# One-hot look-up of an expert's slots in a mixture-of-experts layer: float32 operands replaced by the rounded float format, the gate weight held in two columns

## The chip, the core and the metric

The kernel runs on one core of a Trainium2 chip. A time is the device time of one execution in microseconds. The kernel before took 1482.64 us, the median of three runs from 1482.58 to 1485.44. The profile is of a separate execution.

## The reference

One decoder layer on 512 tokens of width 1024: a mixer (a state-space scan beside sliding-window attention), then a mixture of experts, then a norm. The change touches the experts alone, which compute

```
logits = xt @ w_router + b_router
top_val, top_idx = lax.top_k(logits, 4)          # of 32 experts
gate = softmax(top_val)
# tokens sorted by expert, each expert's list padded to blocks of 128 rows
hid = clamped_swiglu(xb @ w1[e] + b1[e])         # 1024 -> 2 x 1024
ys  = (hid @ w2[e] + b2[e]) * row_gate           # 1024 -> 1024
out = segment_sum(ys, row_tok)                   # back to the tokens
```

so every expert needs, for each of its 128 slots (rows), the number of the token in it and that token's gate weight.

## The kernel before

The first 276 us of the span hold the mixer, the output projection and the router. From there on the 32 experts follow one another. An expert has 12 chunks of weights of 1 MB, each a tile of 128 x 2048 float32. SyncE loads them into a ring of 12 slots (line 626, as soon as VectorE is done with what the slot held), ScalarE writes the rounded high part `w_hi` of a chunk (L586), VectorE the rest `w_lo` (L595), and TensorE multiplies with both (`products`): eight matmuls with `w_hi` (L1027 and L1028), four with `w_lo` (L1033), each of 512 columns. `w_hi` and `w_lo` have three buffers each, and a chunk's matmuls release them by the semaphore `chunk_used`. All these operands have the type fp32r, the rounded float format.

The slots are looked up with a one-hot matrix. `pos` holds each token's place in an expert's list. `slot_masks` (VectorE, L822) compares it with the numbers 0 to 127, for each of four groups of 128 tokens, and so makes `onehot`, 4 x 128 x 128. `slots` (TensorE, L1053) multiplies `onehot` with `slot_rhs`, whose four columns per expert are the token's number, its gate weight, a one and a zero, and sums over the four groups into four columns of PSUM bank 7. `slot_scalars` (VectorE, L832 to L838) reads these: `slot_token`, `slot_gate` (scaled by 1/ALPHA), `valid`, and `slot_row`, the row to add the result to. GpSimd gathers the tokens' rows by `slot_token` (L662) and scatters the results by `slot_row` (L671). TensorE turns the gathered rows (L1064) and the hidden layer (L1072) with 128-column transposes.

The order on each engine is written out by hand. The look-up for expert e+2 stands in expert e's iteration: the masks between two `w_lo` chunks, the four matmuls between the seventh and the eighth chunk (j = 6 and 7 of `iteration`), the scalars after the `w_lo` of the ninth. So 30 of the 32 look-ups stand inside iterations. Those of the experts 0 and 1 stand ahead of all (`a_pass`), together with the sums of gates and `b2` (`constants`, L1121 and L907) that are added to `h`.

`slot_rhs` is filled once: GpSimd writes the ones, the zeros and the token numbers early (L1275 to L1278), VectorE copies the gates in (L506) at the end of `router_dve`, and then makes `pos` (L508, L510). `step` there makes VectorE wait for its own last instruction, `mark` doesn't.

Of the kernel before, what the change touches and what calls it, by code (L numbers as in the profile page):

```python
# [19 lines left out]
F32 = mybir.dt.float32  # L20
F32R = mybir.dt.float32r
U32 = mybir.dt.uint32
ALU = mybir.AluOpType
ACT = mybir.ActivationFunctionType
AX = mybir.AxisListType

P = 128
T = 512
TT = T // P
# [6 lines left out]
E = 32  # L36
# [25 lines left out]
ALPHA = 1.702  # L62
# [54 lines left out]
def build(nc, stream, x, w_dt, vectors, consts, rel_bias, norm_ffn_g, norm_final_g, w_router,  # L117
          b1, b2, out):
    _, where = shape_constants()


# [7 lines left out]
    def at(name, shape, dtype, offset):  # L129
        return nc.alloc_sbuf_tensor_at(name, shape, dtype, offset=base + offset)  # L130
# [11 lines left out]
    off = SMALL  # L142
    main_w = sum(where[n][1] for n in MAIN_CONSTS)
    vec_w = sum(w for _, w in VECTORS)
    main = at("main", [P, main_w], F32, off); off += (4 * main_w + 31) // 32 * 32
    vec = at("vec", [P, vec_w], F32, off); off += (4 * vec_w + 31) // 32 * 32
    slot_rhs = at("slot_rhs", [P, TT, E, 4], F32, off); off += 16 * TT * E
    pos = at("pos", [P, TT, E], F32, off); off += 4 * TT * E
    smalls_end = off
    assert off <= A, (off, A)  # L150
# [25 lines left out]
    off = B + 48160  # L176
# [38 lines left out]
    off = TMP + 28672  # L215

    def small(name, cols, dtype=F32):
        nonlocal off
        t = at(name, [P, cols], dtype, off)
        off += (4 * cols + 31) // 32 * 32  # L220
        return t
# [24 lines left out]
    R = B + 32768  # L246
    ffn_g = at("ffn_g", [P, D], F32, R)
    wr = at("wr", [P, DK, E], F32, R + 4096)
    off = R + 5120
# [21 lines left out]
    sig = at("sig", [P, T], F32, R + 4096)  # L271
    hid_hi = [at(f"hid_hi{i}", [P, 4, P], F32R, R + 6144 + 2048 * i) for i in range(2)]
    hid_lo = [at(f"hid_lo{i}", [P, 4, P], F32R, R + 10240 + 2048 * i) for i in range(2)]
    onehot = at("onehot", [P, TT, P], F32, R + 14464)
    sel = [at(f"sel{i}", [P, P], F32R, R + 16512 + 512 * i) for i in range(2)]
    off = R + 17536
    slot_gate = small("slot_gate", E)
# [5 lines left out]
    off = smalls_end  # L283
# [5 lines left out]
    off = A + 83456  # L289
# [17 lines left out]
    bank = [psum[:, i, :] for i in range(8)]  # L307

    with ExitStack() as ctx:
        def sem(name):  # L310
# [52 lines left out]
        rhs_filled, count_made, b2_ps, acc_made, b1_hi_done, b1_lo_done, h_rms = map(  # L363
            sem, ("rhs_filled", "count_made", "b2_ps", "acc_made", "b1_hi_done", "b1_lo_done", "h_rms"))
# [7 lines left out]
        hid_t_ps, hid_hi_made, hid_lo_made, scattered, slot_parts = map(  # L372
            sem, ("hid_t_ps", "hid_hi_made", "hid_lo_made", "scattered", "slot_parts"))
# [71 lines left out]
        def router_dve(dve, mark, step, steps):  # L445
            V = nc.vector
# [3 lines left out]
            def tokens(first, last):  # L450
                for t in range(first, last):
                    V.scalar_tensor_tensor(u2[t][:, :], h[:, t, :], rms2[:, t:t + 1], ffn_g[:, :],
                                           ALU.mult, ALU.mult).then_inc(u_made, 1)
# [45 lines left out]
            gates3 = gates[:, :].rearrange("p (t i e) -> p t i e", t=TT, i=3)  # L499
# [2 lines left out]
            V.tensor_copy(gates3[:, :, 1:3, :], gates3[:, :, 0:1, :].to_broadcast([P, TT, 2, E])  # L502
                          ).then_inc(gates_made, 1)
            tokens(2, TT)
            dve.wait_ge(rhs_filled, 4)
            mark(V.tensor_copy(slot_rhs[:, :, :, 1], gates3[:, :, 0, :]))  # L506
            dve.wait_ge(pos_ps, 1)
            step(V.scalar_tensor_tensor(pos[:, :, :].rearrange("p t e -> p (t e)"),  # L508
                                        bank[5][:, 0:TT * E], 1.0, mask[:, :], ALU.add, ALU.mult))
# [61 lines left out]
        Y0, HT, XT = 4, 6, 7  # L571
# [238 lines left out]
        def moe_dve(dve):  # L810
            V = nc.vector
            f = lambda a: a.bitcast(F32)

            def low(j, g):
                slot, _, parts = chunk_slot(j)
                low_of(dve, slot, g * PER_EXPERT + (IT + j + 1), parts)
# [13 lines left out]
            def slot_scalars(e, g):  # L830
                dve.wait_ge(slot_ps, g + 1)
                V.tensor_copy(slot_token[:, bass.ds(e, 1)], bank[XT][:, 0:1]).then_inc(slot_parts, 1)  # L832
                V.tensor_scalar(slot_gate[:, bass.ds(e, 1)], bank[XT][:, 1:2], 1.0 / ALPHA, None,
                                ALU.mult).then_inc(slot_parts, 1)
                V.tensor_scalar(valid[:, :], bank[XT][:, 2:3], -1.0, 1.0, ALU.mult, ALU.add
                                ).then_inc(slot_parts, 1)
                dve.wait_ge(slot_parts, g * 3 + 3)
                V.scalar_tensor_tensor(slot_row[:, bass.ds(e, 1)], const["trash"], valid[:, 0:1],  # L838
                                       bank[XT][:, 0:1], ALU.mult, ALU.add).then_inc(slot_info, 1)
# [27 lines left out]
            def iteration(e, g, par, last, far):  # L867
# [20 lines left out]
                if not last:  # L888
                    low(8, g)
                    if far:  # L890
                        slot_scalars(e + 2, g + 2)
                    low(9, g)
                    hid_part(g, 1)
                    low(10, g)
                    low(11, g)
                    clamp(g + 1, 0, g * PER_EXPERT + (IT + 10))
                    low(12, g)
                    hidden(g + 1, 0)
                    low(13, g)
                    low(14, g)  # L900
# [16 lines left out]
            def a_pass(base, first):  # L917
                for e in range(2):
                    slot_masks(e, base + e)
                    if first and e == 0:  # L920
                        dve.wait_ge(gates_hi_made, 1)
                        V.tensor_tensor(gates_hl[E:2 * E, :], bank[6][E:2 * E, :],
                                        f(gates_hl[E:2 * E, :]), ALU.subtract).then_inc(gates_t_made, 1)
                        dve.wait_ge(b2_hi_done, 1)
                        V.tensor_tensor(b2_hl[2 * E:3 * E, :], b2_sb[2 * E:3 * E, :],
                                        f(b2_hl[2 * E:3 * E, :]), ALU.subtract
                                        ).then_inc(b2_lo_done, 1)
                    if first and e == 1:
                        constants(0)
                    slot_scalars(e, base + e)  # L930
# [339 lines left out]
        @block.gpsimd  # L1270
        def _(pool):
            nc.gpsimd.memset(conv_in[:, :, 0:4], 0.0).then_inc(pads_made, 1)
            nc.gpsimd.memset(k_t[:, 0:P], 0.0).then_inc(pads_made, 1)
            nc.gpsimd.memset(v_tok[:, 0, :], 0.0).then_inc(pads_made, 1)
            nc.gpsimd.memset(slot_rhs[:, :, :, 2], 1.0).then_inc(rhs_filled, 1)  # L1275
            nc.gpsimd.memset(slot_rhs[:, :, :, 3], 0.0).then_inc(rhs_filled, 1)
            pool.wait_ge(const_loaded, 80)
            nc.gpsimd.tensor_copy(slot_rhs[:, :, :, 0], const["tokens"].rearrange("p (t o) -> p t o", o=1)  # L1278
                                  .to_broadcast([P, TT, E])).then_inc(rhs_filled, 1)
            nc.gpsimd.memset(power[:, :], -0.5).then_inc(rhs_filled, 1)  # L1280

            def inverse_root(made, c, col, done):
                pool.wait_ge(made, c + 1)
                nc.gpsimd.tensor_tensor(rms[:, col:col + 1], rms[:, col:col + 1], power[:, 0:1],
                                        ALU.pow).then_inc(done, 1)

            pool.wait_ge(rhs_filled, 4)
            for c in range(TT):
                inverse_root(amean_made, c, TT + c, arms_made)
            pool.wait_ge(cum_exp, 3)  # L1290
            for c in range(TT):
                pool.wait_ge(tok_made, 2 * c + 1)
                if c:
                    pool.wait_ge(y_ps, c)
                xt = x_toks[c % 2][:, :].rearrange("p (h d) -> p h d", h=HEADS)

                def per_head(a):
                    return a.rearrange("p (h o) -> p h o", o=1).to_broadcast([P, HEADS, HD])

                o3 = lambda a: a[:, :].rearrange("p (h d) -> p h d", h=HEADS)  # L1300
                nc.gpsimd.tensor_tensor(o3(xdt), xt, per_head(dt[:, 8 * c:8 * c + 8]), ALU.mult
                                        ).then_inc(xs_made, 1)
                pool.wait_ge(xs_made, 3 * c + 1)
                nc.gpsimd.tensor_tensor(o3(xdd), o3(xdt), per_head(dend[:, 8 * c:8 * c + 8]),
                                        ALU.mult).then_inc(xs_made, 1)
                if c:
                    pool.wait_ge(y_read, c)
                nc.gpsimd.tensor_tensor(o3(xskip), xt, per_head(v["d_skip"]), ALU.mult
                                        ).then_inc(xs_made, 1)
                if c:  # L1310
                    inverse_root(mean_made, c - 1, c - 1, rms_made)
            inverse_root(mean_made, TT - 1, TT - 1, rms_made)
            moe_pool(pool)
# [194 lines left out]
        def _(dve):  # L1508
# [271 lines left out]
            add(14)  # L1780
            add(15)
            router_dve(dve, mark, step, steps)
            moe_dve(dve)

# [344 lines left out]
```

## Time and profile before

| | value |
|---|---|
| median of three runs | 1482.64 us |
| profiled execution | 1484.34 us |
| its span | 1482.4 us |
| TensorE matmuls, busy | 1427.7 us, 96% |
| VectorE, busy | 1233.7 us, 83% |
| ScalarE, busy | 994.9 us, 67% |
| GpSimd, busy | 157.7 us, 11% |
| DMA, over the span | 315 GB/s |
| mean granted clock of TensorE | 0.98 |

PE stands for TensorE's matmuls, PEld for its weight loads, DVE for VectorE, ACT for ScalarE, POOL for GpSimd, SP for SyncE. L1053 is line 1053 of the kernel. A shape `128x512 fp32r<-128x512 f32` is partitions by elements, written from read; the loads and matmuls show f32 for rounded operands too. In a timeline the first number is the start, the second how long the piece took. A matmul is pipelined, so its duration is longer than the distance to the next one's start; the distance is what it costs.

### The profile page before, as it was taken

To read this page: it belongs to the slowest core of one execution; us is meant where nothing else is said; L and a number is where in the kernel's file an instruction comes from. 1 tells how busy PE (TensorE), PEld (TensorE's weight loads), DVE (VectorE), ACT (ScalarE), POOL (GpSimd) and SP (SyncE) were. 2 spreads that over 40 slices of the span, in tenths; PEclk is the share of its full clock that TensorE was granted. 3 is DMA by queue.
4 is the path that set the end of the run, shared out by engine and by line. 5 is a ranking of instruction groups with operands and counts; after the bars stand their busy time and mean duration, and the time that the engine had idled before them with its cause. 6 is when DMAs were issued, how large, how long until landed. Compare 5 with 4: busy or idle time off the path is not lost.

```text
span 1482.4 us, 20758 instructions
## 1 busy us (share of the span) xinstructions
PE 1427.7 (96%) x6878; PEld 1178.9 (80%) x6878; DVE 1233.7 (83%) x1267; ACT 994.9 (67%) x935; POOL 157.7 (11%) x100
## 2 busy tenths in 40 slices
PE   6999898699999999999999999999999999999996
PEld 4778787578888888888888888888888888888884
DVE  5486354789999999999999999999999999999896
ACT  5445644177777777777777777777777777777773
POOL 0000120001111111111111111111111111111101
PEclk9999998599999999999999999999999999999998
DMA  7311304699999999999999999999999999999954
GB/s 303 112 57 58 128 29 175 202 377 377 371 376 378 372 373 367 372 378 374 371 369 377 368 376 371 375 374 373 371 374 374 370 377 367 376 373 373 372 202 144
DMA packets 73734, 467.28 MB, mean 315 GB/s; under 512 B 9173, under 2 KB 10750, under 8 KB 23006
## 3 DMA queue, kind: packets, MB, share of 16 engines
q1 hardware_dynamic: 64622, 433.75, 76.1%
q0 software_dynamic: 9072, 33.03, 8.4%
q8 instruction: 21, 0.34, 0.1%
q14 instruction: 19, 0.16, 0.0%
HBM read 443.67 MB, written 23.08 MB: 315 GB/s over the span
## 4 chain that ended last, share of the span: by engine, by line
PE 91%; DVE 3%; ACT 3%; issue 1%; DMA 1%; POOL 0%; SPq 0%; DVEq 0%; ACTq 0%; POOLq 0%
PE psum L1027 24%; PE psum L1028 23%; PE psum L1033 23%; PE psum L1042 2%; PE psum L1064 2%; PE psum L1802 2%; PE psum L1072 2%; PE psum L1804 2%; PE psum L1803 2%; PE psum L1053 2%; PE psum L1792 1%; PE psum L1794 1%; PE psum L1793 1%; PE psum L1915 1%; PE psum L1889 1%
## 5 line engine op out<-in xcount | busy, mean ns | idle before, releaser
L595 DVE TENSOR_TENSOR w_lo<-ring,w_hi 128x2048 fp32r<-128x2048 f32 x384 | 876.2, 2289 | 99.2 <-ACT w_hi L586 98.8
L586 ACT ACTIVATE w_hi<-ring 128x2048 fp32r<-128x2048 f32 x384 | 735.5, 1916 | 146.8 <-PE psum L1033 146.8
L1027 PE MATMUL psum<-w_hi,xe_hi 128*128 128x512 f32 x1024 | 410.7, 401 | 4.3 <-issue 4.3
L1028 PE MATMUL psum<-w_hi,xe_lo 128*128 128x512 f32 x1024 | 402.0, 393 | 0.0
L1033 PE MATMUL psum<-w_lo,xe_hi 128*128 128x512 f32 x1024 | 276.0, 392 | 0.2 <-DVE w_lo L595 0.2
L1027 PEld LDWEIGHTS psum<-w_hi,xe_hi 128*128 128x128 f32 x1024 | 193.1, 189 | 45.0 <-issue 5.1
L1033 PEld LDWEIGHTS psum<-w_lo,xe_hi 128*128 128x128 f32 x1024 | 192.7, 188 | 42.5 <-DVE w_lo L595 0.6
L1028 PEld LDWEIGHTS psum<-w_hi,xe_lo 128*128 128x128 f32 x1024 | 193.3, 189 | 39.2
L1027 PE MATMUL psum<-w_hi,hid_hi 128*128 128x512 f32 x512 | 205.9, 402 | 1.4 <-DVE hid_lo L863 1.4
L1028 PE MATMUL psum<-w_hi,hid_lo 128*128 128x512 f32 x512 | 200.1, 391 | 0.0
L662 POOL DMA_INDIRECT xe<-u_dram,slot_token x32 | 74.1, 2314 | 599.4 <-DVE slot_row L838 580.7
L1033 PE MATMUL psum<-w_lo,hid_hi 128*128 128x512 f32 x512 | 137.3, 390 | 0.0
L1033 PEld LDWEIGHTS psum<-w_lo,hid_hi 128*128 128x128 f32 x512 | 96.1, 188 | 20.6
L1027 PEld LDWEIGHTS psum<-w_hi,hid_hi 128*128 128x128 f32 x512 | 96.3, 188 | 20.2 <-DVE hid_lo L863 1.6
L1028 PEld LDWEIGHTS psum<-w_hi,hid_lo 128*128 128x128 f32 x512 | 96.4, 188 | 18.3
L671 POOL DMA_INDIRECT acc_dram<-y_sb,slot_row x31 | 56.8, 1831 | 456.3 <-ACT y_sb L738 456.3
L730 ACT ACTIVATE hid_hi<-psum 128x512 fp32r<-128x512 f32 x64 | 38.3, 599 | 99.0 <-PE psum L1072 99.0
L719 ACT ACTIVATE xe_hi<-psum 128x512 fp32r<-128x512 f32 x64 | 38.4, 599 | 77.1 <-PE psum L1064 77.1
L1802 PE MATMUL psum<-xg_hi,w_hi 128*128 128x512 f32 x112 | 46.1, 411 | 14.2 <-DVE w_lo L1529 14.2
L863 DVE TENSOR_TENSOR hid_lo<-psum,hid_hi 128x512 fp32r<-128x512 f32 x64 | 44.0, 687 | 9.9 <-ACT hid_hi L730 9.9
L852 DVE TENSOR_SCALAR lin<-psum 128x512 f32<-128x512 f32 x64 | 43.6, 681 | 1.7 <-PE psum L1033 1.7
L858 DVE SCALAR_TENSOR_TENSOR lin<-sig,lin 128x512 f32<-128x512 f32 x64 | 43.7, 683 | 0.9 <-ACT sig L726 0.9
(267 smaller groups left out, 1375.4 us busy)
## 6 DMA issues: line engine op xcount, KB each, us to landing
ring<-stream SPq DMA_DIRECT2D x399, 1024.0 KB, 7.3
acc_dram<-h SPq DMA_DIRECT2D x5, 512.0 KB, 10.3
h<-x SPq DMA_DIRECT2D x1, 2048.0 KB, 7.6
u_dram<-u SPq DMA_DIRECT2D x4, 512.0 KB, 5.6
fin<-acc_dram SPq DMA_DIRECT2D x4, 512.0 KB, 6.6
y<-fin SPq DMA_DIRECT2D x4, 512.0 KB, 2.6
bias_flipped<-band_dram SPq DMA_DIRECT2D x1, 1024.0 KB
b_raw<-b SPq DMA_DIRECT2D x4, 256.0 KB, 7.2
```

The lines of the kernel that those rows point to most:

```text
L586: nc.scalar.activation(w_hi[parts][:, :], ring[ringslot][:, :], ACT.Copy).then_inc(hi_done, 1)
L595: nc.vector.tensor_tensor(w_lo[parts][:, :], ring[ringslot][:, :], w_hi[parts][:, :].bitcast(F32), ALU.subtract).then_inc(lo_done, 1)
L662: G.indirect_dma_start(out=xe[e % 2][:, :], out_offset=None, in_=u_dram[:, :], in_offset=bass.IndirectOffsetOnAxis(ap=slot_token[:, e:e + ...
L671: G.indirect_dma_start(out=acc_dram[:, :], out_offset=bass.IndirectOffsetOnAxis(ap=slot_row[:, e:e + 1], axis=0), in_=y_sb[e % 2][:, :], i ...
L719: A_(xe_hi[par][:, 4 * i:4 * i + 4, :].rearrange("p k s -> p (k s)"), bank[at], ACT.Copy).then_inc(xt_hi_made, 1)
L852: V.tensor_scalar(lin[:, :], bank[LINEAR[half]], 1.0 + LIMIT, 1.0 - LIMIT, ALU.min, ALU.max).then_inc(lin_made, 1)
L858: V.scalar_tensor_tensor(lin[:, :], sig[:, :], GLU_TOP, lin[:, :], ALU.min, ALU.mult).then_inc(hid_made, 1)
L863: V.tensor_tensor(hid_lo[half][:, :, :].rearrange("p f s -> p (f s)"), bank[HT], f(hid_hi[half][:, :, :].rearrange("p f s -> p (f s)")), A ...
L1027: MM(outs[n], xh[:, k0 + i, :], wh[:, i, cols], start=(first and i == 0), stop=False)
L1028: MM(outs[n], xl[:, k0 + i, :], wh[:, i, cols], start=False, stop=False)
L1033: ins = MM(outs[n], xh[:, k0 + i, :], wl[:, i, cols], start=False, stop=(last and i == 1))
L1802: MM(dst, w3h[:, k, cols], xg_hi[:, k, :], start=(k == 0), stop=False)
```

## The change

The tiles `onehot` and `slot_rhs` take the type fp32r in place of float32, so that the products of L1053 are made in the rounded format; a float32 matmul is two passes in the trace (256 matmul records for 128 instructions). The rounded format does not hold a float32 number in full, so the gate weight, already scaled by 1/ALPHA, is put in two columns: its rounded value in column 1, the rest in column 3, which held the zero. For the filling VectorE has two instructions instead of one, and GpSimd a memset less. `slot_scalars` adds the two columns with a reduction where it scaled one column. The token's number (up to 511) and the one are exact in the format. Nothing else is changed.

```diff
-    slot_rhs = at("slot_rhs", [P, TT, E, 4], F32, off); off += 16 * TT * E
+    slot_rhs = at("slot_rhs", [P, TT, E, 4], F32R, off); off += 16 * TT * E
-    onehot = at("onehot", [P, TT, P], F32, R + 14464)
+    onehot = at("onehot", [P, TT, P], F32R, R + 14464)
@@ router_dve
-            dve.wait_ge(rhs_filled, 4)
-            mark(V.tensor_copy(slot_rhs[:, :, :, 1], gates3[:, :, 0, :]))
+            dve.wait_ge(rhs_filled, 3)
+            step(V.tensor_scalar(slot_rhs[:, :, :, 1], gates3[:, :, 0, :], 1.0 / ALPHA, None,
+                                 ALU.mult))
+            mark(V.scalar_tensor_tensor(slot_rhs[:, :, :, 3], gates3[:, :, 0, :], 1.0 / ALPHA,
+                                        slot_rhs[:, :, :, 1].bitcast(F32), ALU.mult, ALU.subtract))
@@ slot_scalars
-                V.tensor_scalar(slot_gate[:, bass.ds(e, 1)], bank[XT][:, 1:2], 1.0 / ALPHA, None,
-                                ALU.mult).then_inc(slot_parts, 1)
+                V.tensor_reduce(slot_gate[:, bass.ds(e, 1)], bank[XT][:, 1:4:2], AX.X, ALU.add
+                                ).then_inc(slot_parts, 1)
@@ GpSimd
-            nc.gpsimd.memset(slot_rhs[:, :, :, 2], 1.0).then_inc(rhs_filled, 1)
-            nc.gpsimd.memset(slot_rhs[:, :, :, 3], 0.0).then_inc(rhs_filled, 1)
+            nc.gpsimd.memset(slot_rhs[:, :, :, 2].bitcast(F32), 1.0).then_inc(rhs_filled, 1)
```

On VectorE, at the end of `router_dve` and the start of the experts, this stands in a row before:

```order
L502 COPY gates<-gates 128x4x64
L452 SCALAR_TENSOR_TENSOR u_2_146<-h,rms_165,ffn_g 128x1024
L452 SCALAR_TENSOR_TENSOR u_3_147<-h,rms_165,ffn_g 128x1024
L506 COPY slot_rhs<-gates 128x128
L508 SCALAR_TENSOR_TENSOR pos<-psum,mask 128x128
L510 TENSOR_SCALAR pos<-pos 128x128
```

and this now, with the lines of the changed kernel:

```order
L502 COPY gates<-gates 128x4x64
L452 SCALAR_TENSOR_TENSOR u_2_146<-h,rms_165,ffn_g 128x1024
L452 SCALAR_TENSOR_TENSOR u_3_147<-h,rms_165,ffn_g 128x1024
L506 TENSOR_SCALAR slot_rhs<-gates 128x128
L508 SCALAR_TENSOR_TENSOR slot_rhs<-gates,slot_rhs 128x128
L511 SCALAR_TENSOR_TENSOR pos<-psum,mask 128x128
L513 TENSOR_SCALAR pos<-pos 128x128
```

One instruction more stands ahead of `pos`. On TensorE, around a look-up in an iteration, the list reads the same in both kernels but for the line numbers; before it is

```order
L1033 MATMUL psum<-w_lo_66,xe_hi_173 128x512 x4
L1051 REGISTER_ALU
L1053 ISA
L1053 MATMUL psum<-slot_rhs,onehot 128x4
L1053 ISA
L1053 MATMUL psum<-slot_rhs,onehot 128x4
```

The two last rows stand four times in a row in all. ISA is an operation on a register that sets the matmul's address, since the expert is a loop variable.

## Rows read from the trace of the kernel before

**Rows 1.** Busy time by stretch, and for each the granted clock (PEclk).
```profile
core 0: us, PE busy (x) PEld busy (x) DVE busy (x) ACT busy (x) POOL busy (x), PEclk, DMA share, GB/s
276.00:303.00 27.00, 21.28 (x76) 17.33 (x77) 19.29 (x29) 6.32 (x5) 2.30 (x2) 0.64 0.69 233
306.00:1380.00 1074.00, 1073.52 (x5045) 887.08 (x5045) 976.40 (x853) 792.01 (x588) 122.45 (x58) 1.00 1.00 373
1467.00:1469.50 2.50, 2.50 (x7) 1.92 (x7) 1.15 (x1) 0.00 (x0) 0.00 (x0) 0.52 0.00 0
```
**Rows 2.** Waits of TensorE and ScalarE, 306 to 1380 us: total, times, longest.
```profile
PE psum L1033 <- DVE w_lo L595: 0.2, 1, 0.2
PE psum L1027 <- issue: 0.2, 1, 0.2
...
ACT w_hi L586 <- PE psum L1033: 126.9, 204, 1.3
```
**Rows 3.** Timeline of the matmuls around one look-up: start, duration.
```profile
765.80 0.95 PE L1053 MATMUL psum<-slot_rhs,onehot 128*128 x8
766.62 0.48 PE L1027 MATMUL psum<-w_hi,xe_hi 128*128 128x512 f32 x1
766.93 0.39 PE L1028 MATMUL psum<-w_hi,xe_lo 128*128 128x512 f32 x1
767.16 0.40 PE L1027 MATMUL psum<-w_hi,xe_hi 128*128 128x512 f32 x1
```
**Rows 4.** Timeline of the weight loads around the same look-up.
```profile
765.58 1.09 PEld L1053 LDWEIGHTS psum<-slot_rhs,onehot 128*128 128x128 f32 x8
766.59 0.19 PEld L1027 LDWEIGHTS psum<-w_hi,xe_hi 128*128 128x128 f32 x1
766.70 0.19 PEld L1028 LDWEIGHTS psum<-w_hi,xe_lo 128*128 128x128 f32 x1
```
**Rows 5.** Weight loads by line, 306 to 1380 us: count, busy us, mean ns.
```profile
L1027 PEld LDWEIGHTS psum<-w_hi,xe_hi 128*128 128x128 f32 x940 | 176.8, 188 | 37.0 <-issue 0.6 <-ACT w_hi L586 0.2
...
L1053 PEld LDWEIGHTS psum<-slot_rhs,onehot 128*128 128x128 f32 x232 | 30.4, 192 | 2.4
...
L1064 PEld LDWEIGHTS psum<-main,xe 128*128 128x128 f32 x236 | 29.1, 139 | 8.0 <-DVE xe_lo L843 0.5
```
**Rows 6.** VectorE by line: duration ns min/median/max, first and last start.
```profile
L822 DVE TENSOR_SCALAR onehot<-main,pos x128: 274/279/287, 275.5 to 1375.3; 128x128 f32<-128x128 f32 x128
...
L976 DVE TENSOR_SCALAR last_sel<-main,last_row x4: 277/279/286, 1463.4 to 1464.0; 128x128 fp32r<-128x128 f32 x4
...
L833 DVE TENSOR_SCALAR slot_gate<-psum x32: 145/147/150, 278.5 to 1389.5; 128x1 f32 x28, 128x1 f32<-128x1 f32 x4
...
L491 DVE TENSOR_REDUCE gsum<-gexp x1: 170/170/170, 269.6 to 269.6; 128x4 f32<-128x16 f32 x1
```
**Rows 7.** Timeline: the `w_lo` that TensorE reaches soonest, and its first use.
```profile
780.89 2.28 DVE L595 TENSOR_TENSOR w_lo<-ring,w_hi 128x2048 fp32r<-128x2048 f32 x1
...
785.90 0.62 PE L1033 MATMUL psum<-w_lo,xe_hi 128*128 128x512 f32 x2
```
**Rows 8.** Transfers, 400 to 1400 us: issue to landing; and SyncE's queue waiting.
```profile
ring<-stream SPq DMA_DIRECT2D x329, 1024.0 KB, 7.3
...
SPq L626 <- DVE w_lo L595: 798.9, 328, 3.8
```
**Rows 9.** Timeline where the experts begin.
```profile
274.65 0.27 DVE L506 COPY slot_rhs<-gates 128x128 f32<-128x128 f32 x1
274.79 0.28 DVE L508 SCALAR_TENSOR_TENSOR pos<-psum,mask 128x128 f32<-128x128 f32 x1
275.11 0.23 DVE L510 TENSOR_SCALAR pos<-pos 128x128 f32<-128x128 f32 x1
...
276.55 1.84 PE L1053 MATMUL psum<-slot_rhs,onehot 128*128 128x4 f32 x8 [3.06 <-DVE onehot L822]
277.15 1.22 DVE L925 TENSOR_TENSOR b_hl<-b_sb,b_hl 32x1024 fp32r<-32x1024 f32 x1
...
280.30 1.70 PE L1053 MATMUL psum<-slot_rhs,onehot 128*128 128x4 f32 x8
281.86 2.05 PE L1121 MATMUL psum<-b_hl,gates_hl 96*128 96x512 f32 x4
282.36 0.21 DVE L838 SCALAR_TENSOR_TENSOR slot_row<-main,valid,psum 128x1 uint32<-128x1 f32 x1
283.10 2.35 DVE L907 TENSOR_TENSOR h<-h,psum 128x1024 f32<-128x1024 f32 x2 [0.52 <-PE psum L1121]
```
**Rows 10.** Timeline in the tail.
```profile
1467.19 0.63 PE L1179 MATMUL psum<-last_hi,last_sel 128*128 128x512 f32 x1
1467.62 0.63 PE L1181 MATMUL psum<-last_lo,last_sel 128*128 128x512 f32 x1
```

More of the change, by code:

```diff
@@ L1285, in inverse_root @@
                                         ALU.pow).then_inc(done, 1)
-            pool.wait_ge(rhs_filled, 4)
+            pool.wait_ge(rhs_filled, 3)
             for c in range(TT):
```

## The prediction

> **What bounds the kernel now.** I read the busy times by stretch first [rows 1]. From 306 to 1380 us, the stage of the experts, TensorE is busy for 1073.52 of 1074 us at a granted clock of 1.00, VectorE for 976.40 (91%), ScalarE for 792 (74%). The waits say the same [rows 2]: TensorE waits 0.4 us in all, while ScalarE waits 126.9 us for TensorE to give a buffer free. So TensorE alone sets the time of this stage, and what is taken from its stream there comes off the end, as long as the others stay ahead once it runs faster. The timelines [rows 3, 4] then give the price of one look-up, the rest shows who could take TensorE's place.
>
> **The change part by part.**
>
> *The matmuls in the iterations.* A look-up is 8 passes now, two for each of four float32 matmuls. The first starts at 765.80, and the next chunk's first matmul at 766.62 [rows 3]: 0.82 us. What these passes cost is seen in the loads [rows 4]. From the first load at 765.58 to the load behind the block at 766.59 are 1.01 us for eight. The first of them stands beside the last 512-column matmul of the chunk before and takes that one's distance, 0.23 us (766.93 to 767.16 [rows 3]); the other seven take 0.78, so 0.111 us each. A matmul of four columns streams next to nothing, so the distance is that of the 128x128 weight load. With the rounded format each matmul is one pass, four loads go, and the open number is what a load of rounded weights costs.
>
> The trace has such loads. Behind the look-up stand two for the rounded `xe_hi` and `xe_lo`, at 766.59 and 766.70 [rows 4], 0.11 us apart, because the first isn't hidden by a long matmul. Their duration agrees: 188 ns for a rounded load, 192 for a float32 one of the look-up; only the transposes' loads show 139 [rows 5]. So a rounded load costs what a float32 load costs, 0.111 us, and a look-up gives back 4 x 0.111 = 0.446 us. What stands behind the block (0.31 us from the first to the second matmul [rows 3]) stays as it is.
>
> The bounds: at worst a rounded pass goes at the 0.227 us of the 512-column ones, four of them 0.91 us, and nothing is gained; at best the passes vanish behind others, and the 0.89 us of all eight are gained. I take 0.446, the row that is the same operation on the same shape.
>
> The Trainium skill ("TensorE: Matmul & The Clock Gate", section on the weight-path perf modes) says that a fast weight load, about twice as quick by its measurement, is on when 128 weights are loaded and the input type isn't FP32. If that took in the rounded format, the remaining four loads would shrink too. The trace speaks against it: the two rounded loads are 0.11 us apart like the float32 ones. By the rule the sum would be that of the first rival below, by the row it is 0.446 for a look-up.
>
> 30 look-ups stand in iterations: 30 x 0.446 = **13.4 us**.
>
> *Do the others keep ahead?* A period of one expert becomes 36.1 us instead of 36.6 (1074 us hold 29.4 of them). VectorE has 0.91 x 36.6 = 33.3 us of work in it, so 2.8 us remain. The `w_lo` that is reached soonest is done at 783.17 and first used at 785.90 [rows 7], 2.73 us later; the saving of one look-up, 0.45, does not eat that, and since the following `w_lo` are started by buffers that TensorE frees, they come earlier with it. ScalarE waits for TensorE and has more room. The transfers: a chunk lands 7.3 us after its issue, and SyncE's queue stands waiting for `w_lo` for 799 of 1000 us [rows 8]. A slot's turn is 36.6 us, so a chunk lies in the ring for some 29 us less VectorE's share before it is used. The DMA share of 1.00 [rows 1] is a warning, but with engines that couldn't keep up the landing would have grown to the length of the ring.
>
> *VectorE's edits in the iterations.* The masks are written in the rounded format: the same TENSOR_SCALAR with fp32r as its output takes 279 ns in the tail, as `onehot` does [rows 6], so nothing. The reduction in place of the scaling: 170 ns against 147 for the nearest one [rows 6], 0.02 us per expert, between 0 and 0.2, all beside TensorE. If that cover were gone, it would be 0.7 us over 32 experts.
>
> *GpSimd* loses a memset early in the kernel, beside the mixer: nothing.
>
> *Where the experts begin.* The clock is at half there (0.64 in the mean from 276 to 303 [rows 1]). One VectorE instruction more stands ahead of `pos`, with a wait for itself; `pos` L508 to L510 shows such a step, 274.79 to 275.11 [rows 9]: **+0.3 us**, bounds 0.2 and 0.5. Behind it the first look-up becomes shorter by four passes of 0.22, 0.9 us, but this opens nothing: VectorE is busy with L925 until 278.37 and reads the result only then. The second look-up (280.30) is on the path by way of the sums L1121: they start at 281.86, and VectorE waits 0.52 us for them, until 283.10 [rows 9]. With 0.3 more ahead and 0.9 less here they are ready at 282.5. VectorE itself, 0.3 later, is free at about 282.9 instead of 282.57. So it starts at 282.9 instead of 283.10: net **-0.2 us**, bounds -0.5 and +0.5 (the whole step late, with nothing made good). Counting the half-clock start, I put 0.1 to the gain.
>
> *The tail* moves as a whole. Its last matmuls ran at half clock, 0.43 us apart [rows 1, 10] where the full clock has 0.227. That fall comes 0 to 3 us earlier or later against the work when all before it is 13.5 us shorter; eight distances of 0.43 at full clock are 1.6 us less, as many more at half clock about as much more. I take 0 and keep 1.7 us to each side.
>
> Sum: 13.4 + 0.1 = 13.5 us. The profiled execution is 1484.34 us with a span of 1482.4, so 1.9 us lie outside; it becomes 1470.8, its span 1468.9. It was 1.7 us above the median of the runs, 1482.64, which becomes **1469.1 us**.
>
> **The rivals.**
>
> 1. *Rounded weights load faster where a load isn't hidden.* Then the four remaining loads go at half of 0.111: 30 x 4 x 0.055 = 6.7 us more, 1462.5 us. For it speaks only that no short rounded matmuls follow each other in this trace; against it the distance of 0.11 and the 188 ns [rows 4, 5]. 4%.
> 2. *The rounded passes are dearer than their loads.* Each matmul in the loop has a register operation ahead of it; if TensorE's sequencer isn't far enough ahead to hide four of them in 0.45 us, where now they have 0.89, a pass takes up to 0.2 and the gain is 2 to 10 us, say 1476.5. Against it: behind the block the next load follows at once. 5%.
> 3. *Transfers are the ceiling already.* The share of 1.00 at 373 GB/s [rows 1] is for it, 7.3 us to landing against it [rows 8]. Then TensorE would only wait where it computed, and the time stays at 1482.6. 3%.
> 4. *Slower.* TensorE, faster by 0.45 us, comes to a wait for `w_lo` once in an expert, and the granted clock drops in the middle of the stage as it did at the start of it, 0.64 from 276 to 303 [rows 1]. A stretch at half clock costs half its length, so it needs 27 us of it to eat 13.5. At 0.64 in the mean those 27 us were at half for 19.4 (0.36 / 0.5 of them) and so cost 9.7; two such drops cost 19.4: 1488.5. The point from which it decides is the margin of 2.73 us [rows 7], six times the saving. 2%.
>
> **How the numbers follow.** The forecast has 86%, the rivals 4, 5, 3 and 2. Its own range is the 1.7 us of the tail, 0.3 of the head, and 0.01 us on the price of a pass (120 passes, 1.2 us), together some 2.3 to each side: 1466.8 to 1471.4. The runs before have one 2.8 us above the others, so I take 1466.5 to 1471.7. Rivals 1, 2 and 3 lie outside with 12%. Faster by over 0.2% (3 us, what a measurement of this kernel can tell): the forecast and rivals 1 and 2, 0.95. Within 0.2%: rival 3, 0.03. Slower: rival 4, 0.02.
>
> **What would show it.** In the new profile the look-ups are 128 matmuls and 128 loads instead of 256. From the first look-up matmul to the next chunk's first are 0.37 us (0.82 less 0.446); 0.2 is rival 1, over 0.5 rival 2. The weight load keeps its 0.19 us. From 306 to 1380 us TensorE stays busy throughout with under 1 us of waits, and VectorE's share rises from 90.9% to about 92%; a wait of TensorE on a ring load would be rival 3, a PEclk under 1.00 in that stretch rival 4. The first matmul on expert 0 starts between 290.5 and 291.5 instead of at 290.99. I am wrong if one look-up gives back less than 0.35 or more than 0.55 us, or if TensorE waits anywhere for what it saved.

## The result and the profile after

The changed kernel takes 1473.25 us, the median of seven runs (1472.23 to 1478.53), beside 1482.64 (1480.51 to 1485.44) for the kernel before: ratio 0.9941, 95% interval 0.9925 to 0.9958. It is faster, by 9.4 us where 13.5 were forecast, and it lies above the forecast range (1466.5 to 1471.7). The profiled execution took 1473.15 us with a span of 1471.3.

The stage of the experts, the answer to [rows 1] (the kernel after; the columns are those of that group):

```profile
276.00:303.00 27.00, 21.07 (x76) 16.45 (x77) 18.68 (x27) 6.38 (x6) 2.29 (x2) 0.69 0.69 234
306.00:1370.00 1064.00, 1063.51 (x4944) 876.26 (x4943) 977.35 (x857) 794.80 (x590) 122.57 (x58) 1.00 1.00 378
```

TensorE is still busy for all of the stage but 0.49 us, at a granted clock of 1.00; its one wait for `w_lo` there is 0.2 us long, as before [rows 2]. VectorE has gone from 90.9% to 91.9%, and the transfers from 373 to 378 GB/s at the same share of 1.00: the share was no ceiling.

One look-up, matmuls and then loads, the answer to [rows 3, 4] (timeline of the kernel after, start and duration):

```profile
758.72 0.51 PE L1056 MATMUL psum<-slot_rhs,onehot 128*128 x4
759.09 0.47 PE L1030 MATMUL psum<-w_hi,xe_hi 128*128 128x512 f32 x1
759.40 0.39 PE L1031 MATMUL psum<-w_hi,xe_lo 128*128 128x512 f32 x1
...
758.49 0.65 PEld L1056 LDWEIGHTS psum<-slot_rhs,onehot 128*128 128x128 f32 x4
759.06 0.19 PEld L1030 LDWEIGHTS psum<-w_hi,xe_hi 128*128 128x128 f32 x1
```

From the first look-up matmul to the next chunk's first are 0.37 us, where it was 0.82. The saving is the 0.45 us of the forecast. From the first load to the one behind the block are 0.57 us, against 1.01.

The masks and the reduction, the answer to [rows 6] (the kernel after, by line, duration ns min/median/max):

```profile
L825 DVE TENSOR_SCALAR onehot<-main,pos x128: 274/279/283, 275.0 to 1360.6; 128x128 fp32r<-128x128 f32 x128
...
L836 DVE TENSOR_REDUCE slot_gate<-psum x32: 141/147/150, 277.9 to 1374.9; 128x2 f32 x28, 128x1 f32<-128x2 f32 x4
```

Both cost what the instructions before them cost, 279 and 147 ns.

The tail is where the two kernels part. The kernel before, around the end of the last expert (timeline; L1171, a float32 matmul of two passes, only marks that all before it is done):

```profile
1462.93 1.07 PE L1033 MATMUL psum<-w_lo,hid_hi 128*128 128x512 f32 x4
1464.16 0.39 PE L1171 MATMUL psum<-main 128*128 128x4 f32 x2 [0.16 <-issue]
1466.20 0.76 PE L1179 MATMUL psum<-last_hi,last_sel 128*128 128x512 f32 x1 [1.66 <-DVE last_lo L981]
```

and the kernel after, the same place:

```profile
1447.86 1.07 PE L1036 MATMUL psum<-w_lo,hid_hi 128*128 128x512 f32 x4
1449.49 0.27 PE L1174 MATMUL psum<-main 128*128 128x4 f32 x1 [0.56 <-issue]
1452.57 0.27 PE L1174 MATMUL psum<-main 128*128 128x4 f32 x1 [2.81 <-issue]
1454.50 0.76 PE L1182 MATMUL psum<-last_hi,last_sel 128*128 128x512 f32 x1 [1.66 <-DVE last_lo L984]
```

The two passes of one instruction stand 0.13 us apart in all (x2 in one row) before, and 3.08 us apart after; TensorE waits 2.81 us "for issue", that is for nothing that another engine does. From the last expert's last products (1462.93, 1447.86) to the first matmul of the tail (1466.20, 1454.50) are 3.27 us before and 6.64 after: 3.37 us lost.

Where the 11.1 us between the two spans come from:

| stretch | before | after | difference |
|---|---|---|---|
| start to VectorE's filling of `slot_rhs` (L506) | 274.65 | 273.62 | -1.03 |
| from there to expert 0's first product | 16.34 | 16.11 | -0.23 |
| from there to the last expert's last `w_lo` products | 1171.94 | 1158.13 | -13.81 |
| from there to the tail's first matmul | 3.27 | 6.64 | +3.37 |
| from there to the end | 16.2 | 16.8 | +0.6 |

The first row isn't the change's: L506 starts anywhere from 272.6 to 278.9 us in the eleven profiled executions of this document, of edited and unedited kernels alike. Of the third row, 13.4 us are the 30 look-ups. The other 0.5 us were gained before the first of them: at the start of expert 0 TensorE's products left the half clock (0.43 us from matmul to matmul, against 0.23) two to three matmuls sooner. In the last row, half clock lasted longer: from the first to the last of the tail's 16 matmuls are 6.17 us after and 5.02 before, because 12 of the distances are 0.43 us where 6 were. What follows them was 0.6 us shorter.

The marker and the code behind it are reached by a branch. TensorE skips the passes for experts with more than 128 tokens, which these inputs don't need. The branch itself, a compare and branch of TensorE's sequencer, is long in both kernels (by line, before and then after; min/median/max in ns):

```profile
L1165 PEldq COMPARE_BRANCH  x1: 3637/3637/3637, 1460.5 to 1460.5; - x1
```

```profile
L1168 PEldq COMPARE_BRANCH  x1: 4042/4042/4042, 1445.4 to 1445.4; - x1
```

And the instructions are themselves transferred. Queues by kind in the last 22 to 26 us, before and then after (packets, MB, share):

```profile
q8 instruction: 2, 0.03, 0.6%
q14 instruction: 3, 0.02, 0.3%
```

```profile
q8 instruction: 3, 0.05, 0.7%
q14 instruction: 3, 0.02, 0.3%
```

The kernel after fetches one block of 16 KB more (0.05 MB for three, 0.03 for two). Two theories came of this, and the runs below test them. **Theory A**: behind the branch the code comes in a block, and in the changed kernel the block ends right after the marker's first pass, so TensorE waits a second time for the next one; the change shifted the code because it took matmuls out of it. **Theory B**: the wait is chance, or comes of something else that differs. The Trainium skill ("Runtime: NRT & Kernel Launch", section on instruction fetch mechanics) says that instructions are refilled in blocks of 16 KiB, 256 of them, fetched in sequence, and that a taken branch to a place that isn't there yet stalls until its block has come. The 16 KB packets and the 3.6 and 4.0 us of the branch agree with it.

### The profile page after: what moved, and what is told of

The parts are those of the page before. It is cut to its first block, busy times and chain, and to the rows that moved or that the text cites. A ratio compares the mean times of both kernels' runs of the same rounds, so it can differ in the third digit from the quotient of the medians.

```text
span 1471.3 us, 20502 instructions
## 1 busy us (share of the span) xinstructions
PE 1411.3 (96%) x6750; PEld 1161.4 (79%) x6750; DVE 1231.2 (84%) x1268; ACT 995.2 (68%) x935; POOL 157.3 (11%) x99
## 4 chain that ended last, share of the span: by engine, by line
PE 91%; DVE 3%; ACT 2%; issue 2%; DMA 1%; POOL 0%; SPq 0%; DVEq 0%; ACTq 0%; POOLq 0%
PE psum L1030 24%; PE psum L1031 24%; PE psum L1036 24%; PE psum L1045 2%; PE psum L1067 2%; PE psum L1804 2%; PE psum L1075 2%; PE psum L1806 2%; PE psum L1805 2%; PE psum L1794 1%; PE psum L1796 1%; PE psum L1795 1%; PE psum L1056 1%; PE psum L1917 1%; PE psum L1891 1%
## 5 line engine op out<-in xcount | busy, mean ns | idle before, releaser
L1806 PE MATMUL psum<-xg_lo,w_hi 128*128 128x512 f32 x112 | 44.7, 399 | 0.0
L1805 PE MATMUL psum<-xg_hi,w_lo 128*128 128x512 f32 x112 | 44.6, 398 | 0.0
```

The source lines that it names most:

```text
L1805: MM(dst, w3l[:, k, cols], xg_hi[:, k, :], start=False, stop=False)
L1806: ins = MM(dst, w3h[:, k, cols], xg_lo[:, k, :], start=False, stop=(k == DK - 1))
```

## The experiments

Runs of one group shared one chip and the runs of the kernel before (median 1484.55 us for the first four, 1484.12 for the next four, 1483.60 for the last); each ratio is to these. In the code shown, `...` and missing lines are cuts.

### The code's length put back in part: `pad12`

```diff
             with pe.If(most[0] > P):
                 ...
+                for _ in range(12):
+                    MM(bank[XT][:, 0:TT], const["ones"], const["tokens"], start=True, stop=True)
```

> The changed kernel, with 12 float32 matmuls of four columns (two passes each, so 24 loads and 24 matmuls) put into TensorE's branch for experts with more than 128 tokens, which is not taken with these inputs. They are never executed; they only give TensorE's code ahead of the branch's end its old length, because the change took 24 passes out of it (6 look-ups written out, 4 passes each). Theory A (the missing gain of about 3.4 us is lost behind that branch: the code that follows it lies otherwise against what is fetched at once, and TensorE waits a second time, 2.81 us between the two passes of its first instruction there): the second wait goes, the two passes are 0.1 us apart again, the time falls by 2.8 to 3.4 us to about 1469.8 and the ratio to the kernel before is 0.991. Theory B (the granted clock in the tail and chance decide, the code's place does not): the wait of 2.8 us stays or comes and goes, the time stays at 1473.2 within 1 us. Theory C (the gain was over-estimated on the path): same as B, but with the passes 0.1 us apart in no run.

1470.27 us (1469.68 to 1471.33), ratio 0.9905 (0.9890 to 0.9921). The two passes are one row again, 0.13 us apart. Code that is never executed removes the wait, as theory A says. The time is 3 us under that of the changed kernel; that one ran on another chip, and the comparison on one chip stands further down. The count in the expectation, 24 passes, was wrong; the change took out 40, and this run stands 32 instructions short of the kernel before.

### The kernel before with shorter code: `before_short`

```diff
-                for t in range(TT):
+                groups = 1 if later(g) and base_of[0] else TT
+                for t in range(groups):
                     ins = MM(bank[XT][:, 0:4], onehot[:, t, :],
```

where `base_of[0]` is 1 in the branch that is not taken.

> The kernel before, with the look-ups in the branch that is not taken summing over one group of 128 tokens instead of four: 24 passes fewer in TensorE's code, none of them ever executed. TensorE's code thus has the length of the changed kernel's. Theory A: the second wait behind the branch appears here too (2.8 us or more between the two passes of the first matmul there), and the time rises by 2.8 to 3.4 us, ratio 1.002. Theory B and C: the time is that of the kernel before, ratio 1.000, passes 0.1 us apart.

1484.35 us, ratio 1.0001 (0.9991 to 1.0010), no second wait. Against theory A as I had put it, length alone. The recount that followed made it sharper: it is the place of the branch's end, and this kernel has it neither where the kernel before has it nor where the changed one does. (It is 54 instructions short, not 48, since six register operations went too.)

### Eight rounded passes: `double`

```diff
+                for n in range(2):
                     for t in range(TT):
-                    ins = MM(bank[XT][:, 0:4], onehot[:, t, :],
+                        ins = MM(bank[XT][:, 4 * n:4 * n + 4], onehot[:, t, :],
```

> The changed kernel, with each look-up made twice in the rounded format, the second time into four other columns that nothing reads: eight rounded passes where the kernel before has eight float32 ones. The price of a pass by itself: if a rounded pass costs its weight load of 0.111 us as a float32 one does, the distance from one look-up to the next is 36.587 us again (36.140 in the changed kernel, 4 x 0.111 more), and the whole time 1482 to 1483, ratio 1.000. If rounded passes ride along for less, it stays nearer 36.14. By theory A the code also has its old length, so the passes behind the branch are 0.1 us apart, and the distance to the changed kernel is not 13.4 but about 10 us (13.4 less 3.4). By theory B it is 13.4 above the changed kernel, 1486.

1484.10 us, ratio 0.9997 (0.9986 to 1.0008). The look-up is the one of before to the hundredth (timeline):

```profile
766.61 0.95 PE L1057 MATMUL psum<-slot_rhs,onehot 128*128 x8
767.43 0.47 PE L1030 MATMUL psum<-w_hi,xe_hi 128*128 128x512 f32 x1
```

0.82 us for eight, as in [rows 3], and the loads last 192 ns in the median:

```profile
L1057 PEld LDWEIGHTS psum<-slot_rhs,onehot x232: 187/192/193, 327.3 to 1352.6; 128*128 128x128 f32 x116
```

So a rounded pass costs what a float32 pass costs, 0.111 us, and the format by itself is worth nothing here; the number of passes is. Against `pad12` on the same chip it is 13.8 us slower, the whole forecast sum. It has the kernel before's code length, and no second wait.

### VectorE's edits alone: `vector_only`

```diff
-    slot_rhs = at("slot_rhs", [P, TT, E, 4], F32R, off); off += 16 * TT * E
+    slot_rhs = at("slot_rhs", [P, TT, E, 4], F32, off); off += 16 * TT * E
-    onehot = at("onehot", [P, TT, P], F32R, R + 14464)
+    onehot = at("onehot", [P, TT, P], F32, R + 14464)
```

(against the changed kernel)

> The edits on VectorE and GpSimd alone: the gate weight in two columns, the reduction, one memset less, but both tiles stay float32 and TensorE makes its eight passes. All theories: the distance between look-ups stays 36.587 us. Where the experts begin, one step of 0.3 to 0.5 us more stands ahead of pos, so the time is 0 to 0.5 us above the kernel before, ratio 1.000. By theory A TensorE's code has the length of before, so there is no second wait behind the branch.

1483.57 us, ratio 1.0004 (0.9991 to 1.0018). In its timeline the two fillings stand 0.31 us apart and `pos` follows after 0.30:

```profile
272.58 0.28 DVE L506 TENSOR_SCALAR slot_rhs<-gates 128x128 f32<-128x128 f32 x1
272.89 0.39 DVE L508 SCALAR_TENSOR_TENSOR slot_rhs<-gates,slot_rhs 128x128 f32<-128x128 f32 x1
273.19 0.28 DVE L511 SCALAR_TENSOR_TENSOR pos<-psum,mask 128x128 f32<-128x128 f32 x1
```

0.61 us from the first filling to `pos`, where [rows 9] have 0.14: 0.47 us more, too little to see in the time.

### Eighty instructions fewer in the kernel before, first try: `before_m80`

```diff
-                for k in range(4):
+                for k in range(2 if base_of[0] else 4):
                     ins = nc.tensor.transpose(bank[HT][:, P * k:P * k + P], lin[:, P * k:P * k + P],
```

(besides the edit of `before_short`)

> The kernel before, with 80 loads and matmuls fewer in TensorE's code for the branch that is not taken (its look-ups sum over one group instead of four, its transposes of the hidden layer turn two blocks instead of four); none of it is ever executed. The change itself took 80 out: ten look-ups stand in the code (two ahead of the experts, two in the first two iterations, two in the loop, four in the branch not taken), each with four loads and four matmuls fewer. My count of 24 passes for the runs before this was wrong: pad12 stands 32 instructions short of the kernel before, before_short 48, and neither shows the second wait. Theory A, mended (the place of the branch's end within a block of code that is fetched at once decides, not the length alone): at exactly 80 fewer the second wait appears, some 3 us between the two passes of the first matmul behind the branch, one more 16 KB instruction block is fetched in the tail, and the time rises by 2.8 to 3.4 us against the kernel before, ratio 1.002. Theory B (the wait of the changed kernel was chance, or comes of the rounded format): no second wait, ratio 1.000.

1485.05 us, ratio 1.0010 (0.9997 to 1.0022), passes 0.13 us apart, no second wait between them. As it stood, against theory A. The miss was again in the count: 86 instructions had gone, not 80, so by theory A the block ends eight instructions behind the branch instead of two. Its timeline has a short wait just there:

```profile
1468.76 0.39 PE L1175 MATMUL psum<-main 128*128 128x4 f32 x2
1470.80 0.60 PE L1183 MATMUL psum<-last_hi,last_sel 128*128 128x512 f32 x1 [1.66 <-DVE last_lo L981]
1471.84 0.58 PE L1185 MATMUL psum<-last_lo,last_sel 128*128 128x512 f32 x1 [0.44 <-issue]
```

Behind the branch the trace has two loads and two matmuls of the marker, a wait for a semaphore, a load and a matmul, and the next load at 1470.88: eight instructions. The ninth, the matmul of that load, comes at 1471.84, 1.04 us behind the matmul ahead of it, where it is 0.56 in the kernel before. No other kernel waits for issue at this place.

### The changed kernel, moved by 4 and by 80 instructions, and unmoved: `after_pad1`, `after_pad20`, `after_again`

The edit of `pad12`, with 1 and with 20 in place of 12; and no edit.

> The changed kernel with one float32 matmul (two loads, two matmuls) in TensorE's branch that is not taken. Theory A, mended: in the changed kernel only the first load and matmul behind the branch came with the first block; four instructions later the whole of the marker lies in the next block, so there is one wait and not two, and the time is that of pad12, 1470.3, 3 us under the changed kernel. Theory B: as the changed kernel, 1473 to 1474.

> The changed kernel with 20 float32 matmuls (80 loads and matmuls) in TensorE's branch that is not taken, so that its end lies exactly where the kernel before has it. Theory A: no second wait, 1470.3, the same as pad12. Theory B: 1473 to 1474.

> The changed kernel as it is, once more, beside the others on the same chip. Theory A: the wait of some 3 us between the two passes behind the branch is there again, in the same place, and the time is about 3 us above after_pad1 and after_pad20. Theory B: the wait is gone or elsewhere, and all three have the same time.

| kernel | median, us | range | ratio, 95% |
|---|---|---|---|
| after_pad1 | 1470.10 | 1469.66 to 1472.00 | 0.9913 (0.9899 to 0.9928) |
| after_pad20 | 1470.52 | 1469.25 to 1471.80 | 0.9914 (0.9901 to 0.9927) |
| after_again | 1474.84 | 1474.24 to 1475.59 | 0.9941 (0.9928 to 0.9954) |

The marker in `after_again`:

```profile
1451.47 0.27 PE L1174 MATMUL psum<-main 128*128 128x4 f32 x1
1454.76 0.27 PE L1174 MATMUL psum<-main 128*128 128x4 f32 x1 [3.02 <-issue]
```

and in `after_pad1`:

```profile
1450.50 0.39 PE L1176 MATMUL psum<-main 128*128 128x4 f32 x2 [0.41 <-issue]
1452.54 0.47 PE L1184 MATMUL psum<-last_hi,last_sel 128*128 128x512 f32 x1 [1.65 <-DVE last_lo L984]
```

The wait is there again in the kernel unmoved, and a single float32 matmul that is never executed removes it. The ranges don't touch: 4.3 to 4.7 us between the medians. `after_pad1` has the forecast gain (13.5 us are a ratio of 0.9909), and the three kernels with padding, `pad12` among them, can't be told apart by their intervals.

### Exactly eighty fewer: `before_m80x`

```diff
             with pe.If(most[0] > P):
                 ...
+                MM(bank[XT][:, 0:TT], const["ones"], const["tokens"], start=True, stop=True)
+                nc.tensor.transpose(bank[XT][:, 0:P], xe[0][:, 0:P], ident)
```

(added to `before_m80`)

> before_m80 was 86 instructions short of the kernel before, not 80: each matmul taken out of the two look-ups in the loop also took its register operation with it, six in all. This run puts six back into the branch that is not taken (a float32 matmul of two loads and two matmuls, a transpose of one each), so TensorE's code ahead of the branch's end is 80 instructions shorter than before, as in the changed kernel, with look-ups that are float32 and of which nothing that is executed has changed. Theory A (the place of the branch's end in the code): now the second wait of some 3 us stands between the first and the second pass of the marker matmul behind the branch, and the time is 2.8 to 3.4 us above the kernel before, ratio 1.002. In before_m80 the block's end fell eight instructions behind the branch's end, where TensorE waits for VectorE anyway. Theory B (the wait needs something else of the changed kernel, such as the 48 instructions fewer ahead of the branch, or its float format): no second wait, ratio 1.000.

1487.13 us (1485.96 to 1489.44), ratio 1.0022 (1.0013 to 1.0030): 3.5 us slower than the kernel before, with not one executed instruction changed. Around the marker:

```profile
1464.95 0.27 PE L1177 MATMUL psum<-main 128*128 128x4 f32 x1
1467.97 0.38 PE L1177 MATMUL psum<-main 128*128 128x4 f32 x1 [2.75 <-issue]
1470.01 0.77 PE L1185 MATMUL psum<-last_hi,last_sel 128*128 128x512 f32 x1 [1.66 <-DVE last_lo L981]
```

and its instruction transfers in the last 25 us, three blocks of 16 KB as in the changed kernel:

```profile
q8 instruction: 3, 0.05, 0.8%
```

Theory B is out: the rounded format isn't needed, nor the 48 instructions that the change took out ahead of the branch.

**The fetches themselves.** The traces hold the start and the duration of every packet of queue 8. Two of 16 KB belong to the branch in each of the eleven traces. Times in us from the span's start:

| kernel | first block landed | branch ends | second block, start to landing | next instruction held back until | behind the landing |
|---|---|---|---|---|---|
| before | 1462.69 | 1464.11 | 1464.86 to 1465.93 | none | |
| after | 1448.06 | 1449.44 | 1450.18 to 1451.30 | 1452.57, second pass | 1.27 |
| after_again | 1450.07 | 1451.41 | 1452.16 to 1453.48 | 1454.76, second pass | 1.28 |
| before_m80x | 1463.52 | 1464.89 | 1465.64 to 1466.60 | 1467.97, second pass | 1.37 |
| before_m80 | 1467.33 | 1468.70 | 1469.47 to 1470.51 | 1471.84, ninth instruction | 1.33 |

The branch ends 1.34 to 1.46 us behind the landing of the first block in all eleven traces, and the instruction held back starts 1.27 to 1.37 us behind the landing of the second. So both waits end with a fetch, and the place of the block's end agrees with the count of instructions in `after` (two behind the branch) and in `before_m80` (eight). The second block is fetched in every kernel, and TensorE waits for it only where the code crosses into it within a few instructions. In `before_m80` most of that fetch (until 1470.51) lay beside the wait for VectorE, which ended at 1470.80, so only 0.44 us of it show. The third block of the changed kernel starts at 1455.62, behind the second pass (1452.57), so it is a sign of the block's place and not what TensorE waited for. Why `before_m80` fetches no third block isn't shown.

## Why the prediction was wrong

**The bound**: right. TensorE had 0.5 us without a matmul in the stage.

**The price of a look-up**, 0.446 us: right. In the trace the block went from 0.82 to 0.37 us, and `double` shows why: a rounded weight load costs what a float32 one costs. The fast load of the first rival did not come, and the row with the two loads 0.11 us apart had said so.

**Do the others keep ahead**: right. No wait on a transfer came in the stage, and the one on `w_lo` is 0.2 us in both kernels; rivals 2, 3 and 4 did not occur.

**Where the experts begin**: right in its net, and the wait of 0.52 us for the sums [rows 9] is gone as forecast. The step ahead of `pos` is 0.47 us longer in `vector_only`, where 0.3 was forecast between 0.2 and 0.5; from L506 to expert 0's first product is 0.23 us less, where -0.2 was forecast. The sum had 0.1 us for all of this, so the 0.5 us of the half clock that ended sooner were not in it. The check "starts between 290.5 and 291.5" failed, 289.73, since all of this execution was already 1.03 us early at L506. I should have given it as a distance.

**The tail**: this is the step that failed, "the tail moves as a whole". I had given it the clock alone, 1.7 us to each side. But taking matmuls out of a program also moves the code behind them. Ten look-ups stand in TensorE's code, eight instructions shorter each, and 80 instructions less put the end of a 16 KB block between the two passes of the first matmul behind the taken branch. TensorE waits about 3 us there, where the last expert is done and no other work covers it: 3.37 us in the profile, 3.5 us in `before_m80x`, 4.3 to 4.7 in the runs of the changed kernel beside its moved copies. The clock adds to the last figure: the tail's 16 matmuls take 5.12 us from first to last in `after_again` and 3.70, without half clock, in `after_pad1` and `after_pad20`. That term, which the prediction put at nothing within 1.7 us, moved the time by 1.15 us in the changed kernel's profile and stayed inside its bounds. Why the tail's clock differs is open: `pad12`, which has no second wait either, takes 5.25. Without the second wait the forecast holds: `after_pad1` and `after_pad20` have ratios of 0.9913 and 0.9914, `pad12` 0.9905; on 1482.64 us these are 1469.7, 1469.9 and 1468.6 us, with 1469.1 forecast.

What could have warned was in the trace of before: a compare and branch of 3.6 us on TensorE's sequencer, which ends 0.05 us ahead of the marker matmul, the 0.16 us "issue" ahead of that matmul, and a packet of queue 8 within the branch. They show that the tail of this kernel starts with a fetch of code, and that it was hidden because TensorE still had matmuls issued before the branch to work on, from 1460.5 to 1464.0.

That the second wait comes from a block's end is shown twice over: by the kernels with it and their moved copies without it, and by the packets, whose landing ends the wait in each. What remains of the difference between 3.4 and 4.5 us beside the clock was not settled.

## What to carry to other kernels

Here a float32 matmul with few moving columns cost two weight loads, and a rounded one cost one; count loads, not bytes, and look in the trace for two loads that nothing hides. An edit that removes instructions also moves all code behind it: where a taken branch leads to a short, uncovered stretch, look for "issue" waits right behind it, and try a few instructions of padding in code that is not executed before judging an edit worth a few microseconds.

## What the hardware showed that I had not expected

- TensorE's taken branch over the skipped code took 3.4 to 4.9 us (the COMPARE_BRANCH rows of eleven traces: 3.40 in `after_again`, 4.86 in `pad12`), with a 16 KB packet of about 1 us within it. A second block that was needed at once cost another 2.75 to 3.02 us. The Trainium skill ("Advanced Engine Details and Errata", section on control flow timing) has about 108 ns for a compare and branch; the traces show over thirty times that where the target has to be fetched, and the measurement decides.
- One float32 matmul is two instructions for loading and two for multiplying in the stream, and the stream can stall between its passes (3.08 us in the changed kernel).
- Rounded and float32 weight loads of 128x128 both stand 0.111 us apart when nothing hides them, and both are recorded with 192 ns in the look-up.
